# The third expert product as three fp32r products: its matrix split on ScalarE and VectorE

## What was changed

`down` becomes three fp32r products like `up`. ScalarE rounds the third matrix of block n-1 whole in step n (`split_w2`, 128x2048), and VectorE forms its whole remainder. The gated values are rounded by the eviction that was there (`take_g`), and VectorE forms their remainder (`low_g`). The order on both engines becomes: tokens, first half of the next weights, gated values, second half of the next weights, third matrix. `down` waits for the remainders. The third matrix's ring goes from four slots to three, its reload waits for the remainder instead of the product, the shared expert's third matrix gets its own place, and the last gate rows are loaded again at the end.

```diff
@@ sync
-                if RING <= e - 2 < NE:
-                    sp.wait_ge(se["y"], blocks_to(e - 2 - RING))
+                if RAW <= e - 2 < NE:
+                    read = blocks_to(e - 2 - RAW)
+                    sp.wait_ge(se["l2"], read)
                     load_w2(sp, e - 2)
...
@@ tensor
                 def down():
-                    slot = entry(pe, SLOT2, n - 2, 0, RING - 1)
                     pe.wait_ge(se["te"], n - 1)
+                    pe.wait_ge(se["tl"], n - 1)
                     if not (isinstance(n, int) and n == 2):
                         pe.wait_ge(se["ye"], n - 2)
-                    for c in range(2):
-                        for f in range(2):
-                            rows_ = w2r[:, bass.ds(slot, 1), f * D + c * 512:f * D + (c + 1) * 512]
-                            mm = pe.matmul(pY[:, c * 512:(c + 1) * 512], gT[:, f, :],
-                                           rows_.rearrange("p o w -> p (o w)"), start=(f == 0), stop=(f == 1))
+                    pe.wait_ge(se["l2"], n - 1)
+                    for f in range(2):
+                        for c in range(2):
+                            cols_ = slice(c * 512, (c + 1) * 512)
+                            mm = thrice(pY[:, cols_], gHi[:, f, :], gLo[:, f, :], w2Hi[:, f, cols_], w2Lo[:, f, cols_],
+                                        f == 0, f == 1)
                     mm.then_inc(se["y"], 1)
...
@@ scalar
+                def split_w2():
+                    slot = entry(act, SLOT, n - 1, 0, RAW - 1)
+                    act.activation(w2Hi[:, :, :].rearrange("p f n -> p (f n)"), raw_w2(slot), ACT.Copy).then_inc(se["h2"], 1)
...
-                    act.activation(gT.rearrange("p f t -> p (f t)"), pG[:, 0:256], ACT.Copy).then_inc(se["te"], 1)
+                    act.activation(gHi[:, :, :].rearrange("p f t -> p (f t)"), pG[:, 0:256], ACT.Copy)\
+                       .then_inc(se["te"], 1)
...
                 due(act, guard(0), take_x)
-                due(act, guard(-1), next_w13)
+                due(act, guard(-1), lambda: next_w13(0))
+                due(act, guard(1), take_g)
+                due(act, guard(-1), lambda: next_w13(1))
+                due(act, guard(1), split_w2)
                 due(act, guard(2), take_y)
-                due(act, guard(1), take_g)
                 due(act, guard(0), silu)
...
@@ vector
+                def low_g():
+                    dve.wait_ge(se["te"], n)
+                    dve.tensor_tensor(gLo[:, :, :].rearrange("p f t -> p (f t)"), pG[:, 0:256],
+                                      gHi[:, :, :].rearrange("p f t -> p (f t)").bitcast(F32), ALU.subtract)\
+                       .then_inc(se["tl"], 1)
+
+                def split_w2():
+                    slot = entry(dve, SLOT, n - 1, 0, RAW - 1)
+                    dve.wait_ge(se["h2"], n)
+                    dve.tensor_tensor(w2Lo[:, :, :].rearrange("p f n -> p (f n)"), raw_w2(slot),
+                                      w2Hi[:, :, :].bitcast(F32).rearrange("p f n -> p (f n)"), ALU.subtract)\
+                       .then_inc(se["l2"], 1)
...
                 due(dve, guard(0), take_x)
-                due(dve, guard(-1), next_w13)
+                due(dve, guard(-1), lambda: next_w13(0))
+                due(dve, guard(1), low_g)
+                due(dve, guard(-1), lambda: next_w13(1))
+                due(dve, guard(1), split_w2)
                 due(dve, guard(0), product)
```

More of the change, by code:

```diff
@@ L1654, in build @@
     gs, rank, m8, wsum = rsc[:, 384:392], rsc[:, 392:400], rsc[:, 400:408], rsc[:, 408:409]
-    cst = sb("cst", [P, 128 + 128 + 64 + 64 + 1 + 64 + 64 + 64 + 64])
+    cst = sb("cst", [P, 128 + 128 + 64 + 64 + 1 + 64 + 64 + 64])
     tri, ones = cst[:, 0:128], cst[:, 128:256]
@@ L1659, in build @@
     triX, triI = cst[0:NE, 385:449], cst[0:NE, 449:513]
-    step13, step2 = cst[:, 513:577], cst[:, 577:641]
+    step13 = cst[:, 513:577]
     recs = mem.at(M_SC + 8192, NT * TOPK, 2).bitcast(I32)
@@ L1666, in build @@
     w13r = mem.at(M_R, RAW, 2 * KT * FE)
-    w2r = mem.at(M_R + 12288, RING, 2 * D)
+    w2r = mem.at(M_R + 12288, RAW, 2 * D)
     w13s = mem.at(M_R + 12288, 2, KT, FE)
-    SH = RING - 1
+    w2s = mem.at(M_SC + 2048, 2, D)
     gainb = mem.at(M_R + 20480, D)
@@ L1675, in w2_at @@
     def w2_at(e):
-        return mem.at(M_R + 12288 + 2048 * (e % RING), 2, D)
+        return mem.at(M_R + 12288 + 2048 * (e % RAW), 2, D)
     s_cst = sem("s_cst")
@@ L1812, in route_sync @@
             sp.dma_start(w13s[:, a], I[n][0].rearrange("(k p) n -> p k n", p=P)).then_inc(s_shw, 16)
-        sp.dma_start(w2_at(SH), I["w_s2"][0].rearrange("(f p) n -> p f n", p=P)).then_inc(s_shw, 16)
+        sp.dma_start(w2s, I["w_s2"][0].rearrange("(f p) n -> p f n", p=P)).then_inc(s_shw, 16)
         sp.dma_start(recs[:, :, :], I["records"]).then_inc(s_rec, 16)
@@ L1932, in route_vector @@
         select(dve, NT - 2)
-    g2b = modb[:, 0:2, :]
+    g2b = mem.at(M_R + 10240, 2, D)
     ysh = mem.at(M_OA + 2048, NT, D)
@@ L1943, in build @@
     omask = mem.at(M_OB + 2048, NE)
[L1944 to L1947, removed]
+    ecol, scol, icol, oblk, rcol = (small[:, 4 + n:5 + n] for n in range(5))
+    pCnt, pEnd, pList = bank(6)[0:NE, 0:1], bank(5)[:, 0:NE], bank(4)[0:1, 0:3 * P]
+    order = cst[0:1, 0:3 * P].bitcast(I32)
+    pend = cst[0:1, 3 * P:3 * P + NE].bitcast(I32)
     nblk = sb("nblk", [1, 1], I32)
@@ L1958, in build @@
     s_w13 = [sem(f"s_w13_{u}") for u in range(RAW)]
-    s_w2 = [sem(f"s_w2_{u}") for u in range(RING)]
+    s_w2 = [sem(f"s_w2_{u}") for u in range(RAW)]
+    s_g2 = sem("s_g2")
     w13_src = [I[n][0].rearrange("e (p k) n -> p e k n", k=KT) for n in ("w_e1", "w_e3")]
@@ L1967, in load_w2 @@
     def load_w2(sp, e):
-        sp.dma_start(w2_at(e), w2_src[:, e]).then_inc(s_w2[e % RING], 16)
+        sp.dma_start(w2_at(e), w2_src[:, e]).then_inc(s_w2[e % RAW], 16)
     def entry(eng, table, n, low, high):
         return eng.value_load(order[0:1, bass.ds(n + P * table, 1)], min_val=low, max_val=high)
-    ID, EXPERT1, SLOT13, SLOT2 = range(4)
+    ID, EXPERT1, SLOT = range(3)
     xg = [mem.at(B0 + 768 + 1024 * b, D) for b in range(2)]
@@ L1985, in build @@
     wLo13 = [halves(f"e_wlo13_{b}", mem_at + 4 * o, 2, KT, FE) for b, o in enumerate((M_R + 20480, M_OA + 6144))]
+    w2Hi, w2Lo = (halves(n, mem_at + 4 * o, 2, D) for n, o in (("e_w2hi", M_SC + 2048), ("e_w2lo", M_OA)))
+    gHi, gLo = (halves(n, mem_at + 4 * o, 2, P) for n, o in (("e_ghi", B0 + 512), ("e_glo", M_SC + 8192)))
     xHi, xLo = halves("e_xhi", wkvb_at, KT, P), halves("e_xlo", wkvb_at + 4 * 1024, KT, P)
@@ L1989, in build @@
     si = [sb(f"si{b}", [P, 1], I32) for b in range(2)]
-    names = ("gi", "si", "Tx", "xh", "xl", "h13", "l13", "u", "sl", "g", "Th", "te", "y", "ye", "z")
+    names = ("gi", "si", "Tx", "xh", "xl", "h13", "l13", "u", "sl", "g", "Th", "te", "tl", "h2", "l2", "y", "ye", "z")
     se = {n: sem(f"s_e_{n}") for n in names}
@@ L2012, in round_w13, with raw_w2 @@
         act.activation(wHi13[b][:, a].rearrange("p k n -> p (k n)"), raw, ACT.Copy).then_inc(se["h13"], 1)
+    def raw_w2(slot):
+        return w2r[:, bass.ds(slot, 1), :].rearrange("p o w -> p (o w)")
     def wslot(tab, n, w):
@@ L2040, in shared_sync @@
             store_shared(t)
-        load_w2(sp, SH)
     def shared_tensor(pe):
@@ L2055, in down @@
                 for f in range(2):
-                    mm = pe.matmul(bank(2 + c), gT[:, f, :], w2_at(SH)[:, f, c * 512:(c + 1) * 512],
+                    mm = pe.matmul(bank(2 + c), gT[:, f, :], w2s[:, f, c * 512:(c + 1) * 512],
                                    start=(f == 0), stop=(f == 1))
@@ L2088, in shared_tensor @@
         pe.wait_ge(s_ec, 1)
-        for n, col in enumerate((icol, ecol, rcol, dcol)):
+        for n, col in enumerate((icol, ecol, rcol)):
             mm = pe.matmul(pList[:, n * P:(n + 1) * P], col, ident[:, :], start=True, stop=True)
@@ L2162, in shared_vector @@
         chain(dve.tensor_reduce(rcol, omask, AX_X, ALU.add))
-        chain(dve.tensor_tensor(omask, emask, step2, ALU.mult))
-        chain(dve.tensor_reduce(dcol, omask, AX_X, ALU.add))
         chain(dve.tensor_scalar(ecol, ecol, float(NE - 1), None, ALU.min))
@@ L2218, in landed @@
                 if 0 <= e2 < NE:
-                    sp.wait_ge(s_w2[e2 % RING], 16 * (e2 // RING + 1))
+                    sp.wait_ge(s_w2[e2 % RAW], 16 * (e2 // RAW + 1))
                     sp.sem_inc(s_rdy2, 1)
@@ L2238, in _ @@
             sp.wait_ge(se["l13"], 2 * nb)
+            for a in range(2):
+                sp.dma_start(g2b[:, a, :], S["mod_rows"][a:a + 1, 3 * D:4 * D].to_broadcast([P, D])).then_inc(s_g2, 16)
             for b, count in enumerate(((nb + 1) // 2, nb // 2)):
@@ L2361, in take_x, with next_w13 @@
                                        pX[:, 512 * h:512 * (h + 1)], ACT.Copy).then_inc(se["xh"], 1)
[L2363 to L2372, removed]
+                def next_w13(a):
```

(36 more changed lines are left out.)

## The computation

```
def swiglu(x, w1, w3, w2):
    return (jax.nn.silu(x @ w1) * (x @ w3)) @ w2

def routed_experts(h, idx, w, w_e1, w_e3, w_e2):
    ...
    def run_block(args):
        xb, e = args
        return swiglu(xb, w_e1[e], w_e3[e], w_e2[e])

    yd = lax.map(run_block, (xd.reshape(n_blocks, EXPERT_BLOCK, d), blk_e)).reshape(n_rows, d)
    return jax.ops.segment_sum(yd * wd[:, None], td, num_segments=t)
```

## Baseline

| what | value |
|---|---|
| time, median of 3 runs | 1664.03 us (1663.89 to 1665.83) |
| the profiled execution: its time, its span | 1666.16 us, 1664.4 us |
| TensorE busy over the span | 1541.4 us (93%) |
| VectorE, ScalarE busy over the span | 1018.1 us (61%), 731.6 us (44%) |
| from 880 to 1580 us (mostly expert stage) | TensorE busy 686.25 of 700 us, VectorE 422.12, ScalarE 426.23; DMA engines 0.91 busy, 324 GB/s; granted TensorE clock 1.00 |
| chain that ended last, whole span | DMA of expert weights 30%, TensorE 19% |
| chain from 1100 to 1220 us | DMA of expert weights 97.8% |
| start of the first load of an expert, in succession | 1188.27, 1200.49, 1212.33, 1223.61, 1235.07, 1246.08, 1255.05 us |
| ScalarE per block | token rounding 2 x 0.60 us, output eviction 1.10, eviction of the gated values 0.37, SiLU 0.38 |

### Its profile

One profiled execution on the slowest core, in us unless ns is written; L12 is line 12 of the kernel. 1 busy time (PEld: TensorE's weight loads), 2 busy tenths in 40 slices (PEclk: granted clock), 3 DMA queues, 4 the chain that ended last, 5 costly groups with the idle time before them and its releaser, 6 DMA issues.

```text
span 1664.4 us, 25529 instructions
## 1 busy us (share of the span) xinstructions
PE 1541.4 (93%) x7727; PEld 1171.7 (70%) x7728; DVE 1018.1 (61%) x1610; ACT 731.6 (44%) x1083; POOL 683.7 (41%) x741
## 2 busy tenths in 40 slices
PE   7799788889989999989988999999999999999995
PEld 2688687778879999974544666666666666666662
DVE  2866688666667557544764666666656655665554
ACT  2523344334333232211224666666666566666550
POOL 1645276323214333410362445554546445544440
PEclk9999899989999999999999999999999999999997
DMA  9320100000016556436156879999999999999975
GB/s 331 108 101 3 38 1 1 1 1 1 1 26 178 152 145 227 136 116 221 39 217 229 321 255 329 314 351 341 333 329 360 339 327 340 343 331 328 343 257 204
DMA packets 126850, 333.71 MB, mean 200 GB/s; under 512 B 21156, under 2 KB 76584, under 8 KB 102056
## 3 DMA queue, kind: packets, MB, share of 16 engines
q1 hardware_dynamic: 104552, 288.09, 47.1%
q0 software_dynamic: 21440, 42.04, 10.3%
q10 hardware_dynamic: 784, 2.65, 0.4%
HBM read 316.54 MB, written 47.95 MB: 219 GB/s over the span
## 4 chain that ended last, share of the span: by engine, by line
DMA 31%; PE 19%; DVE 2%; SPq 1%; issue 1%; ACT 0%; ACTq 0%; DVEq 0%; POOL 0%; POOLq 0%
DMA mem<-in_w_e 30%; PE psum L1834 4%; PE psum L2317 3%; PE psum L1696 2%; PE psum L2298 2%; PE psum L2300 2%; PE psum L2299 2%; SPq L2224 1%; PE psum L2306 1%; PE psum L2056 1%; PE psum L2347 1%; DMA mem<-sums 0%; PE psum L1855 0%; DVE e_wlo L2420 0%; DMA sums<-mem_h,si 0%
## 5 line engine op out<-in xcount | busy, mean ns | idle before, releaser
L2420 DVE TENSOR_TENSOR e_wlo<-mem,e_whi 128x2048 fp32r<-128x2048 f32 x140 | 314.6, 2289 | 177.2 <-ACT e_whi L2012 177.0
L2012 ACT ACTIVATE e_whi<-mem 128x2048 fp32r (+1 forms) x140 | 260.5, 1908 | 108.2 <-SPq L2217 91.4
L2254 POOL TENSOR_TENSOR held<-nhalf 1x1 f32<-1x1 f32 x206 | 144.2, 700 | 297.7 <-ACT mem_h L2380 146.1
L2317 PE MATMUL psum<-mem 128*128 x560 | 253.4, 595 | 11.7 <-ACT mem L2388 11.6
L2298 PE MATMUL psum<-e_whi,e_xhi 128*128 128x512 f32 x560 | 228.1, 407 | 2.9 <-DVE e_xlo L2428 2.9
L2300 PE MATMUL psum<-e_wlo,e_xhi 128*128 128x512 f32 x560 | 222.1, 397 | 0.0
L2299 PE MATMUL psum<-e_whi,e_xlo 128*128 128x512 f32 x560 | 222.0, 396 | 0.0
L2317 PEld LDWEIGHTS psum<-mem 128*128 128x128 f32 x560 | 100.9, 190 | 115.6 <-issue 115.4
L1570 POOL TENSOR_TENSOR w_lo<-mem,w_hi 128x1024 fp32r<-128x1024 f32 x30 | 83.5, 2803 | 144.7 <-ACT w_hi L1507 144.7
L2298 PEld LDWEIGHTS psum<-e_whi,e_xhi 128*128 128x128 f32 x560 | 105.7, 189 | 25.7 <-issue 2.4
L2300 PEld LDWEIGHTS psum<-e_wlo,e_xhi 128*128 128x128 f32 x560 | 105.5, 188 | 25.6
(11 more groups left out here) (335 smaller groups left out, 3341.7 us busy)
## 6 DMA issues: line engine op xcount, KB each, us to landing
mem<-in_w_e SPq DMA_DIRECT2D x192, 1024.0 KB, 10.6
mem<-in_w_mod SPq DMA_DIRECT2D x24, 1024.0 KB, 11.1
mem<-in_w_in SPq DMA_DIRECT2D x16, 512.0 KB, 4.6
sums<-mem SPq DMA_DIRECT2D x10, 512.0 KB, 5.4
mem<-sums SPq DMA_DIRECT2D x10, 512.0 KB, 6.2
mem<-in_x_sample SPq DMA_DIRECT2D x8, 512.0 KB, 12.0
mem<-in_w_in SPq DMA_DIRECT2D x2, 2048.0 KB, 8.2
mem<-in_w_oa SPq DMA_DIRECT2D x8, 512.0 KB, 5.7
```

The costliest lines, as they stand in the source:

```text
L2012: act.activation(wHi13[b][:, a].rearrange("p k n -> p (k n)"), raw, ACT.Copy).then_inc(se["h13"], 1)
L2254: pool.tensor_tensor(held[:, c:c + 1], nhalf[0:1, 0:1], nhalf[0:1, 0:1], ALU.add)
L2317: mm = pe.matmul(pY[:, c * 512:(c + 1) * 512], gT[:, f, :], rows_.rearrange("p o w -> p (o w)"), start=(f == 0), stop=(f == 1))
L2420: dve.tensor_tensor(wLo13[b][:, a].rearrange("p k n -> p (k n)"), raw, wHi13[b][:, a].rearrange("p k n -> p (k n)").bitcast(F32), ALU.subt ...
```

## Measured

New time over old: 1.0219, so slower.

The changed kernel takes 1702.57 us (median of 4 runs, 1700.0 to 1703.01), the kernel before beside it 1664.93 us (1663.89 to 1668.65): a ratio of 1.0219, 95% interval 1.0199 to 1.0238. It is slower by 37.6 us. The profiled execution of the changed kernel spans 1698.3 us, 33.9 us more than before.

What follows compares the result with a forecast made beforehand. A loop of waits through VectorE's remainders and TensorE was to set about 10.5 us a block, 0.35 us more than now, some 24 us over 70 blocks: 1687 us, 8 times in 10 between 1657 and 1715 us.

Steps and rivals of the forecast that it cites:

- TensorE saves about 0.7 us a block: Expert stage: fp32 third product, 3.6 us, becomes twelve fp32r products, 2.8 us; 50 us over 70 blocks if TensorE alone paced.
- The loop closes at 10.5 us: Expert stage: VectorE's four remainders end near 12.0 us, TensorE's 9.0 us follow; half the sum, 0.35 us a block more.
- 10.14 us a block before: Expert stage before the change: one block's time between sets of token transposes, with TensorE hardly waiting.
- the two limits: Expert stage: TensorE's 10.14 us a block and expert weight loads, one expert in about 11.1 us for 1.09 blocks.
- The loads get ahead and cost nothing: Expert weight loads: with blocks longer at about 10.5 us, they get a little ahead and add no time.
- The other side, 1648 us: Expert stage: remainders overlap better, TensorE's shorter block counts until weight loads bind, ending near 1648 us; faster given 0.2.

## Afterwards

### Why the prediction was right, and where it was off

The prediction said slower, and gave 1687 us with 1657 to 1715 us around it; the kernel took 1702.57 us. The main cause of the measured slowdown is a loop of waits through VectorE's longer list, for which TensorE has to wait. That is the kind of cause that the prediction named; but the loop that holds is a shorter one than it drew, and it goes through ScalarE's order as well. The number that shows it: with the split of the third matrix moved ahead of the second half of the next weights on ScalarE and VectorE, and nothing else changed, the kernel took 1669.64 us, 32.9 us less than the change as made. So it is the order, far more than the amount of work, that costs the time.

**TensorE saves about 0.7 us a block.** Right in size. With the third matrix's loads cut to an eighth, so that TensorE alone sets the pace, a block took 10.13 us in the kernel before and 9.51 us with the new third product and the better order: 0.62 us. Over 69 steps that is 43 us, where 50 had been counted, and the two kernels took 1653.17 and 1614.43 us.

**The loop closes at 10.5 us.** This is the step that failed. The prediction drew a loop over two blocks: the tokens are transposed and rounded, the first half of the next weights is rounded, VectorE runs four remainders end to end behind that one wait, and third product, transposes and first products follow. The timeline of the changed kernel shows another, shorter ring that closes in every block in 10.69 us: third product, transposes, gated values on ScalarE, second half of the next weights, its remainder, the third matrix's remainder, third product. VectorE waits twice a block, 0.94 and 0.99 us, because ScalarE, which works in order, stops 1.01 us for TensorE's transposes between the two halves. Over all blocks the mean is 10.71 us. With only the gated values put behind the second half, the kernel took 1678.95 us: that one place in the order is worth 23.6 us. In that kernel the loop that was drawn does appear where weights are on time: the four remainders run without a gap, TensorE waits for the last in every second block, and two blocks take 20.37 us. So it closes at 10.2 us, 0.3 less than counted, against 10.33 us a block before the change. By itself it would hardly have made a block longer; most of the slowdown came from the ring that the prediction missed.

**10.14 us a block before.** It was read from one block. Over 69 steps the mean was 10.33 us; 10.13 us is what TensorE needs when the loads are light. That the two limits lie close together was right, but the loads were not behind: they already cost about 0.2 us a block. Both ends of the difference were low by 0.2 us, and so it came out nearly right by luck: 0.38 us a block where 0.35 had been counted, 26.2 us where 24 had been.

**The loads get ahead and cost nothing.** Right: ScalarE's wait for landed weights went from 81.4 to 0.5 us, and cutting the third matrix's loads to an eighth did not help the changed kernel (1713.22 us against 1702.57).

**The end was left out.** Behind the last block the two splits have nothing to hide under. TensorE idled 5.54 us before the last third product, and from the last block's tokens to the end it is 57.6 us, 50.9 before: 6.8 us that the sum did not have. 26.2 and 6.8 us and 0.9 us ahead of the stage make the 33.9 us between the two profiles.

**The other side, 1648 us.** It was held that with better overlap TensorE's shorter block would count until the loads bind. They bind sooner: with nearly all of the third matrix's split taken out (the third product then uses the first block's matrix) and the loads whole, the kernel took 1661.74 us, 0.26% less than before, while TensorE's busy time in 500 us fell from 495.33 to 468.94 us. That is where the hoped-for 50 us went: first into the ring, and behind the ring stand the loads. Only with both taken away, the third matrix's split put ahead of the second weight half and its loads cut to an eighth, does it appear, at 1614.43 us.

With the third matrix ahead and the loads whole, the kernel was still 0.21% slower than before. Between the two profiles it is the end that does it: the stage from the first to the last block's tokens is 2.9 us shorter and begins 0.7 us later, but from the last tokens to the end it is 55.9 us, 50.9 in the kernel before. TensorE's remaining 21.6 us of waits for the remainder come only where weights land late. What stays open: how much these waits cost there, beside the late weights themselves, and why the changed kernel got no faster but some 10 us slower with lighter loads.

### What to carry to other kernels

When work moves from a full engine to engines with room, adding up their busy time isn't enough: follow each engine's list in order and look for a ring that comes back to its start within one step, and add the waits inside it. Put what another engine waits for ahead of what is needed only in the next step, and don't place a wait for that other engine in the middle of a long list. And before a saving is counted, ask what is next in line: here the loads already cost 0.2 us a block before the change, and with nearly all of the split's work taken out they still held the kernel to 1661.74 us, so even the best order could show little of the saving.

### What the runs showed of the hardware

GpSimd's gather grew although nobody touched it: the instruction's mean went from 1058 ns to 2881 ns. The gather's group before, and below it after (busy, mean ns):

```profile
L2268 POOL DMA_INDIRECT mem<-h,gi x68 | 72.0, 1058 | 35.1 <-issue 35.1
```

```profile
L2275 POOL DMA_INDIRECT mem<-h,gi x65 | 187.3, 2881 | 33.9 <-issue 33.9
```

In the changed kernel's timeline one gather runs beside a weight remainder:

```profile
1214.45 3.01 POOL L2275 DMA_INDIRECT mem<-h,gi  x1 [0.51 <-issue]
```

It starts at 1214.45, inside the weight remainder that VectorE began at 1214.22, and ends at 1217.46, 1.03 us after VectorE went on to the next instruction at 1216.43: as if it had stood still until then and taken its usual 1.06 us. In the kernel with nearly all of the third matrix's split taken out, the mean is 1058 ns again. The Trainium skill says in "SBUF — State Buffer", section "Who interferes with whom", that a VectorE instruction with two SBUF inputs contends with a GpSimd instruction that reads SBUF, and that the order of issue decides which of the two blocks; this trace agrees, with 3.01 us for the gather that came second, beside 1.06. No cost in time is seen here: TensorE never waited for a gather in the changed kernel.

After its 5.54 us of idle time TensorE's last third product ran slowly. The granted clock from 1659.90 to 1664.90 us is 0.56, against 1.00 in the stage:

```profile
1660.91 0.63 PE L2307 MATMUL psum<-e_w2lo,e_ghi 128*128 128x512 f32 x1
1661.34 0.63 PE L2305 MATMUL psum<-e_w2hi,e_ghi 128*128 128x512 f32 x1
```

The starts are 0.43 us apart, where 0.23 us is usual, so most of it went at the lower of the two levels, 1.2 GHz. The twelve matmuls take some 2 us longer for it, part of the 6.8 us at the end. In the changed kernel with the third matrix's loads cut to an eighth the same was seen inside the stage: in the three blocks where TensorE had idled 1.84, 1.93 and 2.22 us before the third product, part of it ran at 0.43 us a matmul, and each block took 13.1 us in place of 10.7. Not every such wait brought it: after 1.87, 1.85 and 1.91 us in other blocks the spacing stayed at 0.23 us.
